# Experts in a ring of eleven weight slots, with each pair's down product behind gate and up of the next pair

## The diff under test

The ring has eleven slots of one expert (the last in the layer norm's rows and a new buffer for its down weights). Gate and up of expert e are issued ahead of down of expert e - 2. TensorE forms the down product of pair u - 1 after gate and up of pair u; ScalarE, VectorE and the scatter follow one pair behind. The extra pairs keep the old order. GpSimd forms the residual rows of tiles 3 and 4 ahead of the main pairs. Some semaphores are merged.

```diff
-RING = 5
+RING = 11
+PAIRS_IN_RING = (RING + 1) // 2
...
-        EXPERT_AT = [[(W, 0), (W, 3072)], [(W, 6144), (W, 9216)],
-                     [(HTF, 0), (Z, 4096)], [(HTF, 3072), (OTF, 0)], [(OTF, 3072), (GR, 0)]]
...
+        EXPERT_AT = [(W, 0), (W, 3072), (W, 6144), (W, 9216), (HTF, 0), (Z, 4096), (HTF, 3072), (OTF, 0),
+                     (OTF, 3072), (GR, 0), (LNF, 0)]
...
+        EARLY = (3, 4, 5)
+        FIRST_EXTRA = NE - RING
...
-                load_main(1, 1)
-                load_main(2, 0)
-                load_main(2, 1)
-                retire(("wo", l, 1))
-                for u in range(NP0):
-                    if u == 3:
+                def load_gate_up(e):
+                    if e in EARLY:
+                        return
+                    if e == 6:
 
                         filled(sp, "lg", l, 4)
                         sp.wait_ge(h_ready, 5 * l + 5)
-                    if u == 4:
+                    if e == 8:
 
                         sp.wait_ge(rt_ready, l + 1)
...
-                    for part, read in enumerate((m["gu"], m["down"])):
-                        at_least(sp, read, u - RING + 1)
-                        for i in range(2):
-                            if (u, i) not in ((1, 1), (2, 0), (2, 1)):
-                                load_main(u, i, (part,))
+                    if e == 10:
+                        sp.wait_ge(x_ready, 10 * l + 5)
+                    if e >= RING:
+                        sp.wait_ge(m["gu"], (e - RING) // 2 + 1)
+                    load_main(e, (0,))
+
+                def load_down(e):
+                    if e in EARLY:
+                        return
+                    if e >= RING:
+                        sp.wait_ge(m["down"], (e - RING) // 2 + 1)
+                    load_main(e, (1,))
+
+                for e in EARLY:
+                    load_main(e)
+                retire(("wo", l, 1))
+                for e in range(NE + 2):
+                    if e < NE:
+                        load_gate_up(e)
+                    if e >= 2:
+                        load_down(e - 2)
...
-                                sp.wait_ge(m["x_slot"], j * 4 + (2 * p + part + 1))
+                                sp.wait_ge(m["x_slot"], j * 4 + (1, 3, 3, 4)[2 * p + part])
...
+                residual_rows(3)
+                residual_rows(4)
                 pool.wait_ge(rows_ready, 2 * l + 2)
...
                 for u in range(NP0):
-                    p = u % RING
-                    pe.wait_ge(pair_gu[p], 64 * (uses(p, l) + u // RING + 1))
-                    gate_up(0, u, slot_of_main)
+                    pe.wait_ge(pair_gu[u % PAIRS_IN_RING], 64 * uses(u, l))
+                    gate_up(0, u, 2 * u)
                     if u + 1 < NP0:
                         main_turn(u + 1)
+                    if u:
+                        main_down(u - 1)
                     turn_hidden(0, u)
-                    pe.wait_ge(pair_down[p], 32 * (uses(p, l) + u // RING + 1))
-                    down(0, u, slot_of_main)
+                main_down(NP0 - 1)
```

More of the change, by code:

```diff
@@ L293, in build @@
         IXY = sb("scatter_now", [128, 2], i32)
+        LAST_DOWN = sb("last_down", [128, 1024])
         PS = ctx.enter_context(nc.psum_tensor("ps", [128, 4, 1024], f32))
@@ L333, in build @@
         d_hst = [sem(f"d_hst{i}") for i in range(2)]
-        d_wr = sem("d_wr")
-        rt_hot, d_lnb, wr_folded, rows_ready = sem("rt_hot"), sem("d_lnb"), sem("wr_folded"), sem("rows_ready")
+        rt_hot, wr_folded, rows_ready = sem("rt_hot"), sem("wr_folded"), sem("rows_ready")
         rt_exp_in, rt_exp, rt_mask, rt_ready = sem("rt_exp_in"), sem("rt_exp"), sem("rt_mask"), sem("rt_ready")
@@ L351, in build @@
         MS = [moe_sems(l) for l in range(2)]
-        pair_gu = [sem(f"pair_gu{i}") for i in range(RING)]
-        pair_down = [sem(f"pair_down{i}") for i in range(RING)]
+        pair_gu = [sem(f"pair_gu{i}") for i in range(PAIRS_IN_RING)]
+        pair_down = [sem(f"pair_down{i}") for i in range(PAIRS_IN_RING)]
         gathered = [sem(f"gathered{i}") for i in (2, 3)]
-        d_r5 = sem("d_r5")
+        d_ends = sem("d_gate_and_norm_rows")
         z_ready, y_half = sem("z_ready"), sem("y_half")
@@ L611, in build, with uses, expert_gu, expert_down @@
         NP0 = NE // 2
-        EXPERT_AT = [[(W, 0), (W, 3072)], [(W, 6144), (W, 9216)],
-                     [(HTF, 0), (Z, 4096)], [(HTF, 3072), (OTF, 0)], [(OTF, 3072), (GR, 0)]]
[L614 to L622, removed]
+        EXPERT_AT = [(W, 0), (W, 3072), (W, 6144), (W, 9216), (HTF, 0), (Z, 4096), (HTF, 3072), (OTF, 0),
+                     (OTF, 3072), (GR, 0), (LNF, 0)]
+        DOWN_AT = {5: C[:, COFF["cos"][0]:COFF["cos"][0] + 1024], 6: z(2048, 1024), 8: z(3072, 1024), 9: z(9216, 1024), 10: LAST_DOWN[:, :]}
+        EARLY = (3, 4, 5)
+        FIRST_EXTRA = NE - RING
+        def uses(u, l):
+            return l * len(range(u % PAIRS_IN_RING, NP0, PAIRS_IN_RING)) + u // PAIRS_IN_RING + 1
+        def expert_gu(e):
+            words, at = EXPERT_AT[e % RING]
             return words[:, at:at + 2048]
[L625 to L628, removed]
+        def expert_down(e):
+            words, at = EXPERT_AT[e % RING]
+            if e % RING in DOWN_AT:
+                return DOWN_AT[e % RING]
             return words[:, at + 2048:at + 3072]
@@ L684, in load_item, with load_expert @@
                     store_row(*it["before"][1:])
-            def load_expert(l, e, p, i, first, second, parts=(0, 1)):
+            def load_expert(l, e, to, first, second, parts=(0, 1)):
                 wg = A["moe_w_gate"][l].rearrange("e (p k) f -> e p (k f)", k=KD)
@@ L695, in load_expert @@
                 if 0 in parts:
-                    sp.dma_start(expert_gu(p, i)[:, 0:1024], g).then_inc(first, 16)
-                    sp.dma_start(expert_gu(p, i)[:, 1024:2048], u).then_inc(first, 16)
+                    sp.dma_start(expert_gu(to)[:, 0:1024], g).then_inc(first, 16)
+                    sp.dma_start(expert_gu(to)[:, 1024:2048], u).then_inc(first, 16)
                 if 1 in parts:
-                    sp.dma_start(expert_down(p, i), dn).then_inc(second, 16)
+                    sp.dma_start(expert_down(to), dn).then_inc(second, 16)
             for l in range(2):
@@ L749, in _, with load_main @@
                     sp.wait_ge(d_state, 64)
-                def load_main(u, i, parts=(0, 1)):
-                    load_expert(l, 2 * u + i, u % RING, i, pair_gu[u % RING], pair_down[u % RING], parts)
-                load_main(1, 1)
-                load_main(2, 0)
-                load_main(2, 1)
-                retire(("wo", l, 1))
-                for u in range(NP0):
-                    if u == 3:
+                def load_main(e, parts=(0, 1)):
+                    p = e // 2 % PAIRS_IN_RING
+                    load_expert(l, e, e, pair_gu[p], pair_down[p], parts)
+                def load_gate_up(e):
+                    if e in EARLY:
+                        return
+                    if e == 6:
                         filled(sp, "lg", l, 4)
                         sp.wait_ge(h_ready, 5 * l + 5)
-                    if u == 4:
+                    if e == 8:
                         sp.wait_ge(rt_ready, l + 1)
@@ L780, in _ @@
                             for part in range(2):
-                                sp.wait_ge(m["x_slot"], j * 4 + (2 * p + part + 1))
+                                sp.wait_ge(m["x_slot"], j * 4 + (1, 3, 3, 4)[2 * p + part])
                                 for i in range(2):
-                                    load_expert(l, pair[i], 1 + p, i, m[f"xw{p}"], m[f"xwd{p}"], (part,))
+                                    load_expert(l, pair[i], FIRST_EXTRA + 2 * p + i, m[f"xw{p}"], m[f"xwd{p}"], (part,))
                 sp.wait_ge(moe_done, l + 1)
@@ L859, in _ @@
                 pool.dma_start(LNR[:, 1, :], A["ln_b"][l, 0].partition_broadcast(128)).then_inc(d_ln, 16)
-                pool.dma_start(WR[:, :, 0:4], A["moe_w_group"][l].rearrange("(k p) n -> p k n", p=128)).then_inc(d_wr, 16)
-                pool.dma_start(WR[:, :, 4:36], A["moe_w_expert"][l].rearrange("(k p) n -> p k n", p=128)).then_inc(d_wr, 16)
+                pool.dma_start(WR[:, :, 0:4], A["moe_w_group"][l].rearrange("(k p) n -> p k n", p=128)).then_inc(d_ln, 16)
+                pool.dma_start(WR[:, :, 4:36], A["moe_w_expert"][l].rearrange("(k p) n -> p k n", p=128)).then_inc(d_ln, 16)
                 if l == 0:
@@ L868, in residual_rows @@
                 def residual_rows(t):
-                    pool.wait_ge(d_ln, 32 * (l + 1))
+                    pool.wait_ge(d_ln, 64 * (l + 1))
                     pool.wait_ge(h_ready, 5 * l + t + 1)
@@ L900, in second_norm_rows @@
                     filled(pool, "xT", 1, 2)
-                    pool.dma_start(LNR[:, 0, :], A["ln_g"][l, 1].partition_broadcast(128)).then_inc(d_lnb, 16)
```

(99 more changed lines are left out.)

## What the kernel has to compute

```python
def _hier_moe(h, w_group, w_expert, w_gate, w_up, w_down):
    ...
    combine = jnp.einsum('tk,tke->te', w_top, jax.nn.one_hot(expert_id, N_EXPERTS, dtype=F32))
    hid = jax.nn.silu(jnp.einsum('td,edf->tef', t, w_gate)) * jnp.einsum('td,edf->tef', t, w_up)
    out = jnp.einsum('tef,efd->td', hid * combine.astype(h.dtype)[:, :, None], w_down)
# D_MODEL 1024, EXP_FF 128: gate, up and down of one expert are 512 KB each in float32
```

## The kernel as it stood

| what | before |
|---|---|
| time, median of 3 runs | 1316.21 us |
| span of the profiled execution | 1311.9 us |
| TensorE busy | 1200.5 us (92%) |
| VectorE / ScalarE / GpSimd busy | 590.1 / 350.5 / 186.7 us |
| bytes moved by DMA | 263.50 MB |
| chain of waits: TensorE / DMA / SyncE issue | 75% / 7% / 5% |

### Profiler output for the unedited kernel

How to read it: one execution, slowest core, us unless ns; L and a number is a source line. 1 busy time by engine, 2 the same in 40 slices (tenths; PEclk the granted TensorE clock), 3 DMA queues, 4 the chain that set the end, 5 groups by cost and what they waited for, 6 DMA issues and landing times.

```text
span 1311.9 us, 17530 instructions
## 1 busy us (share of the span) xinstructions
PE 1200.5 (92%) x6771; PEld 694.2 (53%) x6771; DVE 590.1 (45%) x1171; ACT 350.5 (27%) x693; POOL 186.7 (14%) x177
## 2 busy tenths in 40 slices
PE   5999999999999999999998788999999998998784
PEld 2554455545446676455565445755555555664441
DVE  2223333310235676857232116079986855322218
ACT  1334444511314444221121114310023220221122
POOL 1000000010000001130243110700000311352210
PEclk9999999999999999998999899999999999999988
DMA  9514567865010206506999949021115028999953
GB/s 350 198 47 151 177 212 284 282 218 183 17 65 9 69 9 245 202 32 232 367 409 404 398 187 360 14 88 64 65 64 207 34 89 331 408 411 405 367 225 155
DMA packets 97939, 263.50 MB, mean 201 GB/s; under 512 B 12620, under 2 KB 14963, under 8 KB 96963
## 3 DMA queue, kind: packets, MB, share of 16 engines
q1 hardware_dynamic: 81904, 228.26, 45.9%
q0 software_dynamic: 15632, 34.02, 7.0%
q10 hardware_dynamic: 322, 0.12, 0.0%
HBM read 254.53 MB, written 28.79 MB: 216 GB/s over the span
## 4 chain that ended last, share of the span: by engine, by line
PE 75%; DMA 7%; DVE 6%; SPq 5%; ACT 3%; issue 3%; ACTq 0%; DVEq 0%; POOLq 0%
PE ps L2216 17%; PE ps L2227 14%; PE ps L2727 6%; DMA scratch<-in_moe_w_up 4%; PE ps L2106 3%; PE ps L2744 3%; PE ps L2368 3%; PE ps L2530 2%; PE ps L2676 2%; SPq L697 2%; PE ps L2715 2%; PE ps L2511 2%; PE ps L2335 2%; SPq L696 1%; DMA weights<-in_moe_w_up 1%
## 5 line engine op out<-in xcount | busy, mean ns | idle before, releaser
L2216 PE MATMUL ps<-h_cm,weights 128*128 128x512 f32 (+1 forms) x832 | 226.8, 434 | 0.0
L2216 PEld LDWEIGHTS ps<-h_cm,weights 128*128 128x128 f32 x832 | 126.3, 191 | 104.0 <-issue 103.7
L2227 PE MATMUL ps<-weights,mix_cm 128*128 128x512 f32 x256 | 112.2, 595 | 0.0
L1719 DVE SCALAR_TENSOR_TENSOR scratch<-scratch,taps_cm 128x655 f32<-128x655 f32 x120 | 101.5, 897 | 2.5 <-ACT scratch L1289 1.0
L2227 PEld LDWEIGHTS ps<-weights,mix_cm 128*128 128x128 f32 x256 | 47.9, 190 | 56.5 <-issue 56.4
L2011 DVE TENSOR_TENSOR scratch<-ps,scratch 128x128 f32<-128x128 f32 x38 | 11.1, 292 | 146.4 <-ACT scratch L1329 125.8
L2727 PE MATMUL ps<-weights,scratch 128*64 128x256 f32 x544 | 62.3, 380 | 10.3 <-DMA weights<-in_moe_w_up 6.3
L2227 PE MATMUL ps<-weights,h_cm 128*128 128x512 f32 (+1 forms) x208 | 71.4, 502 | 0.0
L2727 PE MATMUL ps<-h_cm,scratch 128*64 128x256 f32 x240 | 58.8, 401 | 11.7 <-DMA scratch<-in_moe_w_up 11.1
L2727 PEld LDWEIGHTS ps<-weights,scratch 128*64 128x64 f32 x544 | 43.6, 137 | 30.9 <-issue 10.6
L1392 DVE COPY mod_parts<-ps 128x512 f32<-128x512 f32 x24 | 16.6, 691 | 93.5 <-PE ps L2106 93.5
(11 more groups left out here) (437 smaller groups left out, 2063.1 us busy)
## 6 DMA issues: line engine op xcount, KB each, us to landing
weights<-in_mod_w SPq DMA_DIRECT2D x13, 2048.0 KB, 8.6
x_tm<-in_mod_w SPq DMA_DIRECT2D x10, 2048.0 KB, 8.6
weights<-in_moe_w_gate SPq DMA_DIRECT2D x34, 512.0 KB
weights<-in_moe_w_up SPq DMA_DIRECT2D x34, 512.0 KB
weights<-in_moe_w_down SPq DMA_DIRECT2D x34, 512.0 KB
weights<-in_ab_w_in SPq DMA_DIRECT2D x5, 2048.0 KB, 12.8
weights<-in_cd_w_in SPq DMA_DIRECT2D x5, 2048.0 KB, 16.2
scratch<-in_moe_w_down SPq DMA_DIRECT2D x18, 512.0 KB
```

What stands on the lines that cost most here:

```text
L1719: ins = V.scalar_tensor_tensor(out=CO[:, j, 0:655], in0=UP[:, j, k:k + 655], scalar=CW[:, 4 * k + j:4 * k + j + 1], in1=CO[:, j, 0:655], o ...
L2216: ins = T.matmul(ps(*name)[:, a:b], w[:, k, col:col + 128], HT[:, k, a:b], start=(k == 0), stop=(k == KD - 1))
L2227: ins = T.matmul(ps(*name)[:, at:at + w.shape[2]], src[:, k, t * 128:t * 128 + 128], w[:, k, :], start=(k == 0), stop=(k == KD - 1))
```

## Forecast, written ahead of the run

The weight stream on the DMA engines bounds each expert stage; 2.6 us per layer, 5.2 us for both, partly hidden, was taken as 4 to 5 us more, giving 1320.5 us, range 1309 to 1328.

## On the chip

Change in run time: +0.84%.

The kernel takes 1326.49 us, the median of six runs, beside 1316.25 us before; the ratio is 1.0084, with a 95% interval of 1.0072 to 1.0096. That is 11 us more (0.0084 x 1316.25), where 4 to 5 us were forecast. The profiled execution has a span of 1325.8 us beside 1311.9 us; it was the longest of the six, and so its stages show a little more than the median does.

The account below looks back on a forecast made before the run.

Parts of the forecast that it names:

- the right sign: Whole kernel: the change makes it slower, chance 0.55, against faster 0.21 and within 0.2% 0.24.
- What bounds the stage: Expert stage of each layer: it ends when the weight stream's bytes are through; only idle DMA time before saturation moves it.
- TensorE's order: Expert stage: filled 0.43 us waits lie beside the stream, gaining nothing; if this order sets the end, 14 us off, 1302 us.
- a short hole: Load queue, eleventh slot: its load waits for the last residual rows on GpSimd and may add a short gap, unsized.
- the engines have a queue already: DMA engines after pair 4's turn: loads are already queued when the eleventh slot's load waits for the last residual rows.
- The term that carried the sum: Down weights of experts 6 and 7 move behind the routing wait into the saturated stretch: 2.6 us per layer, 5.2 both.
- The eleventh slot: Weight ring: the added slot prefetches nothing early, since its load waits for the last residual rows on GpSimd.

## Looking back

### Why the forecast had the right sign and half the size

**What bounds the stage.** The forecast held that each layer's expert stage ends when its weight stream is through, and that idle time ahead of the stream's steady part comes back one for one. That held: in layer 0 the DMA engines stood idle for 7.0 us more in the 34 us behind the first weights of expert 6, and the stage grew by 6.3 us; in layer 1, where the two profiled executions have the same clock in these us, they stood idle for 5.3 us more and the stage grew by 5.25 us. Over both layers the stages grew by 11.6 us and the kernel by 0.84%, 11 us. Once it runs, the stream moves 406 to 410 GB/s as before.

**TensorE's order.** The forecast gave nothing for the down product one pair behind. That held within 0.28%. A pair takes TensorE 6.82 us in place of 7.02, and the gain ends in front of the same wait for the stream. With the two losses below taken away and this order kept, the two stages are 0.1 us longer than before, and the kernel is 1.0016 times before (1.0004 to 1.0028).

**The main cause.** The load of expert 10 goes to the layer norm's rows and waits for the last residual row; it stands in one load queue with all that follow, and no later load passes it. The row ends at 642.01 us, the load is issued at 642.03 us, and the share of the DMA engines in those 20 us is 0.82 in place of 1.01. The forecast named this wait and set it at "a short hole", on the step that "the engines have a queue already". That step failed: the queue that stood in front of the wait ran out first; in the last 4 us ahead of the load the engines were busy for 0.58 of the time. The rows were no surprise in themselves (9.5 us on GpSimd); the term was mis-sized. With the down weights of experts 6 and 7 fetched early, so that this wait and the rows' place are all that is left of the loss, the kernel is 1.0095 times before; with the wait and the rows' place undone as well it is 1.0016. The wait and the rows' place are worth 0.79%, 10.4 us, and so are enough for the whole loss. Of the two the wait is the larger: with the rows kept in their new place and the wait gone, the kernel is 1.0047, and the engines' idle time in those 34 us of layer 0 falls from 10.7 to 4.6 us; to put the rows back as well takes off another 1.5 us.

**The term that carried the sum.** The forecast had 2.6 us per layer from the down weights of experts 6 and 7, which now stand behind the routing. This loss exists: with ten slots and the rows put back, it is all that is left, the kernel is 1.0051 times before, and undoing it as well gives 1.0016, so it is worth 0.35%, 4.6 us, beside 5.2 us forecast. But in the kernel as changed it does not count: to fetch these weights early, with nothing else undone, gave 1.0095 beside 1.0084. All that may be loaded ahead of expert 10 is through before the rows end, whichever way, and an earlier fetch only moves the idle time (6.3 and 3.6 us become 3.9 and 6.8). The size that the forecast found is near a true one, but it belongs to a loss that a larger one covers. Added to the other it would be counted twice. That the forecast had the right sign is therefore in part luck: the term that made it slower does not count in the kernel as changed, and the term that does had no size.

**The eleventh slot.** The forecast said that it prefetches nothing early. That held, as far as a kernel with a later routing can show it: with the rows formed ahead of the routing, so that the load is not held up by them, layer 0 takes 147.81 us from the first gate and up to the results, beside 148.32 before, and layer 1 162.92 beside 162.49 us.

**Open.** With both losses away, 0.16% (0.04 to 0.28) is left that the stages of the profiled execution, 0.1 us longer, do not show; that execution was the shortest of its twelve (1312.55 us, median 1315.75). Of the 6.3 us in layer 0, 1.7 us go with the routing's wait, which ends 14.1 us behind the first weights of expert 6 in place of 12.4, at a granted clock of 0.91 in place of 1.00 in that stretch. In layer 1 the kernel before the change has the 14.1 us too, at 0.92, so the change is not needed for them. But in layer 0 the kernels with ten slots alone and with the early fetch alone have them, and the two kernels that have both do not; why the clock falls inside this stretch in some and ahead of it in others (before the change 0.76 in the 14 us ahead of the first weights of expert 6, after it 0.85) is not settled. The new place of the rows costs 0.31%, 4 us, by the times (1.0047 less 1.0016, from intervals that just miss each other), but 1.9 us by the two stages. The profiled execution with the rows in their new place and the wait gone is 5.6 us longer than the one with the rows put back as well, and 2.2 us of these lie ahead of the expert stage of layer 0, where the two kernels do the same work; so the smaller size is the likelier one.

### What to carry to other kernels

In a stage that a stream of loads bounds, ask of each load what the queue behind it does while it waits: one slot whose buffer comes free late holds up all later loads, and what it costs is the part of its wait that outlasts what is already queued. Losses ahead of the same wait did not add here (0.35% and 0.79% alone, 0.68% together): undo the latest one first, and expect nothing from the earlier ones until it is gone. One more slot and a better order on the engine beside the stream were worth nothing here, since the stream neither started earlier nor moved fewer bytes.

### What the runs showed of the hardware

GpSimd's idle time was not free for VectorE. With GpSimd's four operations of 2.35 us on 128x1024 moved beside VectorE's routing, VectorE's operations on SBUF data, of 0.18 to 0.75 us alone, took 2.06 to 2.42 us, three of them ending within 0.1 us of a GpSimd operation's end, and the kernel was 1.0173 times before, beside 1.0084 with these rows behind the routing. VectorE's operations that read PSUM kept their times beside the same GpSimd operations: 0.19 and 0.32 us there, 0.19 and 0.33 us alone. Where GpSimd forms these rows beside the first pairs, VectorE has only copies and a product from PSUM, and they took 0.69 us for 512 columns and 0.28 to 0.29 us for 128, beside 0.68 to 0.69 and 0.29 us before.

The Trainium skill, "SBUF — State Buffer", section "Who interferes with whom", states that VectorE and GpSimd share one pair of ports, which is held for a whole instruction, that a VectorE instruction with two SBUF inputs contends with a GpSimd instruction that reads SBUF, and that tensor_scalar can take the pair as well. By that rule, the trace agrees: the stretched four are a tensor_scalar on SBUF and three with two SBUF inputs, and the product of one PSUM and one SBUF input (0.32 us) is not stretched.
